# Hybrid attention and recurrence trunk on one core: the longest tile's scores map by map with an early first exponential, and the first tile's copies and squares in another order

## Chip, cores and metric

One core of a Trainium2 chip. The metric is the device time of one execution in microseconds (us); three runs of the kernel before are shown by their median. The engines are called PE (TensorE), VectorE (DVE in rows), ScalarE (ACT), POOL (GpSimd) and SP (the DMA queue's engine).

## What is computed

One layer of a streaming encoder: pre-RMSNorm, one input projection to eight groups of columns, differential attention (4 heads, two score maps of 64 dimensions each, ALiBi, block-causal mask) beside an HGRN2 recurrence (4 heads), gates, output projection, final RMSNorm; for 2,048 prompt frames and 64 sample frames with a cache of 128.

```python
def _diff_attend(q, k, v, q_pos, k_pos, lam, slopes):
    scores = jnp.einsum('bqhmd,bkhmd->bhmqk', q, k).astype(jnp.float32) * ATTN_SCALE
    ...
    scores = jnp.where(visible, scores + bias, -jnp.inf)
    p = jax.nn.softmax(scores, axis=-1)
    a = p[:, :, 0] - lam * p[:, :, 1]
    return jnp.einsum('bhqk,bkhe->bqhe', a.astype(v.dtype), v)
```

The index m of the einsum is the map: each head has two softmaxes, which are subtracted before the product with the values.

## The kernel before, in words

Four heads one after the other; in each, 17 tiles of 128 rows (t = 0 to 15 prompt, t = 16, called SAMPLE, the 64 sample rows). After the heads an output projection runs in a loop. All engines have their order written out by hand; each instruction waits on semaphores for exact counts (`need`, `apart`, `link`). There is no scheduler.

**PE** (`project`, `attend`, L540 to L700): in the step of tile t it projects tile t, columns b = 1 (recurrence) first and b = 0 (attention) after, each 8 pieces kt of three 128x512 matmuls (L563, high and low parts of x and of w). Between the pieces stands the attention of the tile before, t - 1: the scores, two matmuls for each unit of a chunk c (512 keys) and a map m (L685); at b = 0, kt = 2 the recurrence scores (L588, L592), which wait for `k_decayed` (VectorE) and `q_decayed` (POOL); at b = 0, kt = 6 the transposes of the recurrence columns. After the projection come the transposes of the combined scores (L626, wait for `combined`), the recurrence's output, the transposes of tile t's q and k (L664, L665, which wait for kn, `qk_nat`), and the products with the values (L635). The score banks qkb are two, used in turn: a unit waits until the unit two before it was read. The longest prompt tile, t = 15, has 2,048 keys, four chunks, so eight units; they stand in tile 16's step.

**VectorE** (DVE): for each unit it adds the bias and takes a running maximum in one pass (L1167, out to `scores`, maximum to `mxs`), chunk by chunk, map 0 and map 1 in turn; then both maxima are negated and scaled in one instruction (L1177, `nmx`, signal `neg_max`). In between stand `finish` of the tile before and `apply_decay` (L1196 `total`, L1197 `kq`). In the next tile's step follow `recurrence_columns` (L1129, L1130), `sum_scores` (L1091 and five level sums L1098) and `combine` (L1187 reciprocal, L1188, L1190, after `prob_ready`). In the first tile of head 0 it also makes the bias table between the scan of the recurrence (L1150) and `split_qk` (L1118, L1108, the low halves of q and k): two casts (L1074) and a pass over 2,048 columns (L1076).

**ScalarE** (ACT): `recurrence_columns` (L853 to L860) reads pab's bank 1, `softmax_exp` (L913) makes both exponentials, one for each map, `copy_recurrence` (L885 to L887: lf, qt, kt_), `attention_columns` (L837 to L845: qn, kn, vv, zz, ez, all from pab's bank 0), `copy_qk` (L903, L893), `decay_exp` (L922). In head 0 it also makes the input's high parts (`x_high`, L793) and each tile's sum of squares (`x_square`, L785). In tile 16's step it also converts the next head's weights to their high parts (`split_weights`, L806).

```python
                    recurrence_columns(h, t)
                    if first and t == 0:
                        x_high(1)
                        x_square(1)
                    if t == SAMPLE:
                        split_weights(h, 1, (6, 7))
                    if before:
                        softmax_exp(*before)
                    if first and t + 2 < NT:
                        x_square(t + 2)
```

**POOL**: in each step the exponents of the decays (`exponents`, thirteen instructions L1391 to L1397, after VectorE's scan), `head_scales`, its `apply_decay` (L1365, five of L1370, signal `q_decayed`) and the gates. In the first step `x_scale(1)` (L1304 to L1306, the row scale of tile 1, after `x_square(1)`) stands ahead of them; in tile 16's step eight pieces of the next head's low weights (L1324).

**SP** issues the DMAs in program order; in head 0 the load of a tile's rows waits for the square of the tile two before it, and the stores of kn and vv wait for `a_evac`.

Of the kernel before, what the change touches and what calls it, by code (L numbers as in the profile page):

```python
# [65 lines left out]
def chunks_of(t):  # L66
    k0, n = keys_of(t)
    return [(k0 + c, min(512, n - c), c) for c in range(0, n, 512)]
# [24 lines left out]
def hi_of(b, kt):  # L93

    return (0 if b else KT) + kt + 1


# [10 lines left out]
def build(nc, x_turned, norm_turned, x_prompt, x_sample, cache_k, cache_v, state_h, w_heads, lambda_qk, subln_g, rec_lb,  # L108
# [5 lines left out]
    with ctx:  # L114
# [59 lines left out]
        def raw_piece(weights, b, kt):  # L174
# [49 lines left out]
            pb_free=NT, z_ready=NT, gates=NT, rect_t=NT, qk_t=NT + 1, q_split=NT,  # L224
            t_evac=T_USES, qk_done=2 * NCH, kscore_done=2 * NT, qk_free=QK_USES, neg_max=NT, prob_ready=NT,
            combined=NCH, at_t=NCH, pv_done=NT, cum_ready=NT, dist_ready=NT, decay_ready=NT, k_decayed=NT,
# [43 lines left out]
        for t in range(NT):  # L270
            t_use["rec", t] = len(t_use)
            if t > 0:
                for c in range(len(chunks_of(t - 1))):
                    t_use["at", t - 1, c] = len(t_use)
            t_use["qk", t] = len(t_use)
            if t == SAMPLE:
                t_use["cache", t] = len(t_use)
            for c in range(len(chunks_of(t))):
                for m in range(2):
                    qk_use["qk", t, c, m] = len(qk_use)  # L280
                    qk_index[t, c, m] = len(qk_index)
                at_index[t, c] = len(at_index)
            for part in range(2):
                qk_use["rec", t, part] = len(qk_use)
# [22 lines left out]
        def _(sp):  # L307
# [178 lines left out]
            for par in range(2):  # L486
                load_rows(0, par)
            need(sp, HEADS - 1, "neg_max", NT)
            sp.dma_start(gains[:, :], final_g.rearrange("(o d) -> o d", o=1).to_broadcast([P, D_MODEL])
# [37 lines left out]
        def _(pe):  # L527
# [144 lines left out]
            def qk_units(t):  # L672
                return [(c, m) for c in range(len(chunks_of(t))) for m in range(2)]

# [101 lines left out]
        def _(act):  # L776
# [132 lines left out]
            def softmax_exp(h, t):  # L909
                n = keys_of(t)[1]  # L910
                need(act, h, "neg_max", t + 1)
                for m in range(2):
                    last = F(scores[:, m, 0:n], scores[:, m, 0:n], ACT.Exp, bias=nmx[:, m:m + 1], scale=SCALE,  # L913
                             accum_out=sums[:, m:m + 1])
                last.then_inc(S["prob_ready"], 1)

            def decay_exp(h, t):
# [6 lines left out]
            def head(h, first):  # L924
                chain[0] = 0
                for t in range(NT):
                    before = (h, t - 1) if t > 0 else None if first else (h - 1, SAMPLE)
                    if t == SAMPLE:
                        split_weights(h, 1, range(6))
                    recurrence_columns(h, t)  # L930
                    if first and t == 0:
                        x_high(1)
                        x_square(1)
                    if t == SAMPLE:
                        split_weights(h, 1, (6, 7))
                    if before:
                        softmax_exp(*before)
                    if first and t + 2 < NT:
                        x_square(t + 2)
# [9 lines left out]
                    chunks = len(chunks_of(before[1])) if before else 0  # L949
                    attention_columns(h, t, lambda c: copy_weights(*before, (c,)) if c < chunks else None)  # L950
                    if t == SAMPLE:
# [55 lines left out]
        def _(dve):  # L1007
# [140 lines left out]
            def accumulate_decay(h, t):  # L1148
                need(dve, h, "t_evac", rec_use(h, t) + 1)
                v.tensor_tensor_scan(dd[:, NX - 1, :], ones[:, :], lf[:, :], 0.0, ALU.mult, ALU.add  # L1150
                                     ).then_inc(S["cum_ready"], 1)

            def biased_scores(h, t, before):


                chunks = chunks_of(t)
                if t == SAMPLE:
                    apply_decay(h, t)
                zero = SEQ - P - P * (t if t < PT else 1)
                for c, (_, w, off) in enumerate(chunks):  # L1160
                    for m in range(2):
# [22 lines left out]
            def combine(h, t, body):  # L1184

                need(dve, h, "prob_ready", t + 1)
                link(body, v.reciprocal(rsum[:, :], sums[:, :]))  # L1187
# [267 lines left out]
```

## Time and profile before

| | us |
|---|---|
| median of 3 runs (1520.49 to 1521.22) | 1520.91 |
| profiled execution, its own time | 1521.33 |
| span of the profiled execution | 1519.5 |
| PE busy (97% of the span) | 1480.6 |
| ScalarE busy (65%) | 988.6 |
| VectorE busy (58%) | 886.8 |
| POOL busy (45%) | 687.2 |

PE's share is so high that the other engines matter only where PE waits for one of them. A row of the timeline gives the start in us from the span's start, the duration, engine, line and operation, the tile written and the tiles read, and in brackets how long the engine stood idle before it and what ended that. A matmul's duration includes its way through the array, so matmuls overlap. PEclk is the clock that TensorE was granted, 1.00 being full speed.

### The profile page before, as it was taken

How to read it: one execution, taken by the hardware profiler on the slowest of the kernel's cores; microseconds unless marked ns; L12 is line 12 of the kernel's file. 1: busy time of each engine (PE TensorE's matmuls, PEld its weight loads, DVE VectorE, ACT ScalarE, POOL GpSimd, SP SyncE). 2: the span in 40 equal slices, each digit the busy share in tenths (PEclk: the TensorE clock that was granted, in tenths of full speed). 3: DMA queues.
4: the chain of work that ended last, by engine and by line, in shares of the span. 5: the costliest groups of instructions: out<-in, count | busy, mean ns of one | idle time of the engine just before them, and what ended most of it. 6: DMA issues, size and time to landing. Idle time of an engine off the chain costs nothing.

```text
span 1519.5 us, 26587 instructions
## 1 busy us (share of the span) xinstructions
PE 1480.6 (97%) x8212; PEld 1253.4 (82%) x8212; DVE 886.8 (58%) x2588; ACT 988.6 (65%) x2721; POOL 687.2 (45%) x1775
## 2 busy tenths in 40 slices
PE   7999999999999999999999999999999999999997
PEld 6788888877888888878888888778888888888886
DVE  6766667675555556575455566754555566732332
ACT  7888888786666666776666666866666767611211
POOL 5665554466454443575544443665544335500000
PEclk9999999999999999999999999999999999999999
DMA  7543333141432222214322222124322221243332
GB/s 288 189 152 127 126 126 123 62 176 50 158 129 70 70 71 66 62 48 162 130 70 70 71 70 66 65 64 144 129 71 70 70 67 41 84 156 134 124 124 69
DMA packets 75713, 157.32 MB, mean 104 GB/s; under 512 B 8576, under 2 KB 45824, under 8 KB 66880
## 3 DMA queue, kind: packets, MB, share of 16 engines
q1 hardware_dynamic: 75584, 155.75, 29.8%
q8 instruction: 63, 1.03, 0.3%
q14 instruction: 66, 0.54, 0.1%
HBM read 111.16 MB, written 44.56 MB: 102 GB/s over the span
## 4 chain that ended last, share of the span: by engine, by line
PE 83%; DVE 8%; ACT 3%; issue 3%; POOL 1%; SPq 1%; DMA 0%; DVEq 0%; POOLq 0%; ACTq 0%
PE pab L563 39%; PE qkb L685 8%; PE oar L635 8%; PE qkb L750 6%; PE pab L750 6%; PE qkb L592 4%; PE tb L626 4%; DVE scores L1167 2%; DVE masked L1098 1%; DVE kq L1197 1%; PE qkb L588 1%; PE oar L608 1%; PE oar L607 1%; PE oar L605 1%; PE tb L737 1%
## 5 line engine op out<-in xcount | busy, mean ns | idle before, releaser
L563 PE MATMUL pab<-w_hi,xr 128*128 128x512 f32 x2176 | 780.9, 402 | 0.5 <-POOL w_lo L1324 0.4
L563 PEld LDWEIGHTS pab<-w_hi,xr 128*128 128x128 f32 x2176 | 410.9, 189 | 80.5 <-ACT w_hi L806 0.9
L563 PE MATMUL pab<-w_lo,xr 128*128 128x512 f32 x1088 | 425.7, 391 | 0.0
L1391 POOL TENSOR_TENSOR dd<-dd 128x64 f32<-128x64 f32 x340 | 106.3, 313 | 505.1 <-DVE dd L1150 505.1
L563 PEld LDWEIGHTS pab<-w_lo,xr 128*128 128x128 f32 x1088 | 206.0, 189 | 33.3
L1118 DVE TENSOR_TENSOR q<-tb,q 64x128 fp32r<-64x128 f32 x136 | 39.3, 289 | 286.7 <-ACT kp L893 285.7
L685 PE MATMUL qkb<-kp,q 128*128 128x512 f32 (+3 forms) x656 | 186.1, 365 | 7.5 <-DVE mxs L1167 5.8
L913 ACT ACTIVATE scores<-scores,nmx 128x128 f32<-128x128 f32 (+16 forms) x136 | 156.6, 1160 | 13.7 <-DVE nmx L1177 13.7
L685 PEld LDWEIGHTS qkb<-kp,q 128*128 128x128 f32 x656 | 118.5, 188 | 48.0 <-issue 15.4
L635 PE MATMUL oar<-vv,at 128*128 128x128 f32 x1104 | 152.4, 277 | 0.0
L853 ACT ACTIVATE fb<-pab,nrs 128x256 f32<-128x256 f32 x68 | 32.3, 475 | 180.1 <-PE pab L563 180.1
L635 PEld LDWEIGHTS oar<-vv,at 128*128 128x128 f32 x1104 | 136.4, 192 | 2.6 <-ACT at L874 0.7
L1167 DVE CUSTOM_DVE_ANT_0 scores<-qkb,bias,mxs 128x512 f32<-128x512 f32 (+2 forms) x192 | 121.5, 646 | 12.2 <-DVE mxs L1167 5.4
L1167 DVE CUSTOM_DVE_ANT_0 scores<-qkb,bias 128x512 f32<-128x512 f32 (+4 forms) x136 | 84.7, 625 | 71.6 <-PE qkb L685 71.5
L1392 POOL TENSOR_TENSOR dd<-dd 128x64 f32<-128x64 f32 x340 | 104.6, 308 | 0.0
L874 ACT ACTIVATE at<-tb 128x512 f32<-128x512 f32 (+3 forms) x164 | 87.8, 535 | 24.3 <-PE tb L626 23.9
L1370 POOL TENSOR_TENSOR kq<-qt,xx 128x64 f32<-128x64 f32 x340 | 102.6, 335 | 0.0
L1190 DVE SCALAR_TENSOR_TENSOR scores<-scores,cneg 128x512 f32<-128x512 f32 (+4 forms) x164 | 100.6, 662 | 2.4
L1098 DVE TENSOR_TENSOR masked<-masked 128x64 f32<-128x64 f32 x340 | 89.0, 262 | 11.8 <-DVE masked L1091 0.2
L903 ACT ACTIVATE q<-tb 64x128 fp32r<-64x128 f32 x272 | 74.0, 272 | 28.3 <-PE tb L665 25.6
L626 PE MATMUL tb<-ident,scores 128*128 128x128 f32 x552 | 81.5, 274 | 6.4 <-DVE scores L1190 5.6
L1197 DVE TENSOR_TENSOR kq<-kt_,xx 128x896 f32<-128x896 f32 x68 | 85.4, 1256 | 0.0
(158 smaller groups left out, 2721.6 us busy)
## 6 DMA issues: line engine op xcount, KB each, us to landing
xr<-xs SPq DMA_DIRECT2D x51, 1024.0 KB, 5.3
xs<-xr SPq DMA_DIRECT2D x17, 1024.0 KB, 3.9
w_raw<-in_w_heads SPq DMA_DIRECT2D x48, 256.0 KB, 6.1
w_raw<-in_x_turned SPq DMA_DIRECT2D x17, 512.0 KB, 4.5
mix<-mx SPq DMA_DIRECT2D x68, 128.0 KB, 2.2
xr<-mix SPq DMA_DIRECT2D x17, 512.0 KB, 5.1
w_raw<-in_x_prompt SPq DMA_DIRECT2D x16, 512.0 KB, 3.9
scores<-in_x_prompt SPq DMA_DIRECT2D x16, 512.0 KB, 4.5
```

The source lines that it names most:

```text
L563: last = mm(pab[:, b, :], x, w[:, kt, 512 * b:512 * b + 512], start=(kt == 0 and part == 0 and w is w_hi), stop=(kt == KT - 1 and part == 1))
L626: last = tr(tb[0:n, u % 2, b:b + P], scores[:, 0, chunks[c][2] + b:chunks[c][2] + b + n], ident[:, :])
L635: last = mm(oar[:, 0, 0:VD], at[0:n, u % 2, b:b + P], vv[0:n, slot, :], start=(c == 0 and j == 0), stop=(c == len(chunks) - 1 and j == len ...
L685: last = mm(qkb[:, u % 2, 0:w], q2[:, m, part, :], kp[:, m, k0:k0 + w], start=(part == 0), stop=(part == 1))
L750: last = mm(bank[:, b, :], x, w[:, kt, 512 * b:512 * b + 512], start=(kt == 0 and part == 0 and w is w_hi), stop=(kt == KT - 1 and part == 1))
L913: last = F(scores[:, m, 0:n], scores[:, m, 0:n], ACT.Exp, bias=nmx[:, m:m + 1], scale=SCALE, accum_out=sums[:, m:m + 1])
L1098: summed = tt(late, late, level, ALU.add)
L1167: v.tensor_tensor_reduce(out=scores[:, m, off:off + w], in0=qkb[:, u % 2, 0:w], in1=bias[:, zero + off:zero + off + w], scale=1.0, scalar= ...
L1190: stt(scores[:, 0, off:off + w], scores[:, 1, off:off + w], cneg[:, 0:1], scores[:, 0, off:off + w], ALU.mult, ALU.add).then_inc(S["combin ...
L1370: last = g.tensor_tensor(ql[:, late:late + HP].rearrange("p (b r) -> p b r", r=s), *halves, ALU.mult)
L1391: g.tensor_tensor(o[:, :, 0, :], ref, c[:, :, 0, :], sub)
L1392: g.tensor_tensor(o[:, :, 1, :], c[:, :, 1, :], ref, sub)
```

## The change

`units_of` gives the units of a tile; for t = 15 all chunks of map 0 come first, then those of map 1. The score banks and the counts follow it. `softmax_signals` gives the count of `neg_max` and `prob_ready` after a tile, now one more from t = 15 on. VectorE has a pass of its own for that tile, `biased_scores_by_map`: each unit waits for the unit just before it (its maximum goes on from there), each map's maximum is negated as soon as its last chunk is in, and `finish` and `apply_decay` stay behind the second and the fourth unit. ScalarE has `softmax_map`: map 0's exponential ahead of `recurrence_columns` of tile 16, map 1's where both were. In the first step of head 0 ScalarE makes the attention columns ahead of the recurrence copies, and both squares after these.

```diff
+def units_of(t):
+    if t == SAMPLE - 1:
+        return [(c, m) for m in range(2) for c in range(len(chunks_of(t)))]
+    return [(c, m) for c in range(len(chunks_of(t))) for m in range(2)]
+def softmax_signals(t):
+    return t + 1 + (t >= SAMPLE - 1)
...
+            def softmax_map(h, t, m):
+                n = keys_of(t)[1]
+                need(act, h, "neg_max", t + 1 + m)
+                F(scores[:, m, 0:n], scores[:, m, 0:n], ACT.Exp, bias=nmx[:, m:m + 1], scale=SCALE,
+                  accum_out=sums[:, m:m + 1]).then_inc(S["prob_ready"], 1)
...
                     if t == SAMPLE:
                         split_weights(h, 1, range(6))
+                        softmax_map(h, t - 1, 0)
                     recurrence_columns(h, t)
                     if first and t == 0:
                         x_high(1)
-                        x_square(1)
+                        attention_columns(h, t, lambda c: None)
                     if t == SAMPLE:
                         split_weights(h, 1, (6, 7))
-                    if before:
+                    if t == SAMPLE:
+                        softmax_map(h, t - 1, 1)
+                    elif before:
                         softmax_exp(*before)
-                    if first and t + 2 < NT:
+                    if first and 0 < t < NT - 2:
                         x_square(t + 2)
...
-                    attention_columns(h, t, lambda c: copy_weights(*before, (c,)) if c < chunks else None)
+                    if first and t == 0:
+                        x_square(1)
+                        x_square(2)
+                    else:
+                        attention_columns(h, t, lambda c: copy_weights(*before, (c,)) if c < chunks else None)
...
+            def biased_scores_by_map(h, t, before):
+                zero = SEQ - P - P * t
+                chunks = chunks_of(t)
+                for i, (c, m) in enumerate(units_of(t)):
+                    _, w, off = chunks[c]
+                    u = qk_use["qk", t, c, m]
+                    need(dve, h, "qk_done", qk_index[t, c, m] + 1)
+                    if c > 0:
+                        need(dve, h, "qk_free", u)
+                    apart(dve)
+                    v.tensor_tensor_reduce(
+                        out=scores[:, m, off:off + w], in0=qkb[:, u % 2, 0:w],
+                        in1=bias[:, zero + off:zero + off + w], scale=1.0,
+                        scalar=(mxs[:, m, c - 1:c] if c else -3e38), op0=ALU.add, op1=ALU.max,
+                        accum_out=mxs[:, m, c:c + 1]).then_inc(S["qk_free"], 1)
+                    if c == len(chunks) - 1:
+                        need(dve, h, "qk_free", u + 1)
+                        ts(nmx[:, m:m + 1], mxs[:, m, c:c + 1], -SCALE, None, ALU.mult).then_inc(S["neg_max"], 1)
+                    if i == 1:
+                        finish(*before)
+                    if i == len(chunks) - 1:
+                        apply_decay(h, t)
```

How ScalarE's queue reads in the first step of head 0, before (w_raw is the tile's rows, squared in place; pab the projection; tb the transposes):

```order
L793 ACTIVATE xr<-w_raw,gn 128x128 x8
L785 ACTIVATE w_raw,xsq<-w_raw 128x1024 x2
L885 ACTIVATE lf<-tb,lbh 128x128
L886 ACTIVATE qt<-tb 128x128
L887 ACTIVATE kt_<-tb,lbh 128x128
L837 ACTIVATE qn<-pab,xrs 128x128
L838 ACTIVATE kn<-pab,xrs 128x128
```

and with the change, from the same place:

```order
L805 ACTIVATE xr<-w_raw,gn 128x128 x8
L849 ACTIVATE qn<-pab,xrs 128x128
L850 ACTIVATE kn<-pab,xrs 128x128
L854 ACTIVATE vv<-pab,xrs 128x128
L856 ACTIVATE zz<-pab,xrs 128x128
L857 ACTIVATE ez<-pab,nrs 128x128
L897 ACTIVATE lf<-tb,lbh 128x128
L898 ACTIVATE qt<-tb 128x128
L899 ACTIVATE kt_<-tb,lbh 128x128
L797 ACTIVATE w_raw,xsq<-w_raw 128x1024 x2
L915 ACTIVATE q<-tb 64x128 x4
```

The five copies from the projection moved ahead of the three recurrence copies, and the two squares behind both. VectorE's queue at tile 15 of a head, before, from the fourth unit on:

```order
L1167 ISA scores,mxs<-qkb,bias,mxs 128x512
L1167 ISA mxs 128x1
L1196 COPY total<-xx 128x1
L1197 TENSOR_TENSOR kq<-kt_,xx 128x896
L1167 ISA scores,mxs<-qkb,bias,mxs 128x512
```

and with the change:

```order
L1190 ISA scores,mxs<-qkb,bias,mxs 128x512
L1190 ISA mxs 128x1
L1197 TENSOR_SCALAR nmx<-mxs 128x1
L1249 COPY total<-xx 128x1
L1250 TENSOR_TENSOR kq<-kt_,xx 128x896
L1190 ISA scores,mxs<-qkb,bias 128x512
```

One more negation stands ahead of `apply_decay`; the fifth unit starts a maximum of its own. On PE, POOL and SP no instruction changes its place.

## Rows read from the trace of the kernel before

**Rows 1.** Who waited for whom, all engines, whole span; us in total, times, longest us

```profile
PE tb L626 <- DVE scores L1190: 5.6, 4, 1.5
DVE scores L1167 <- DVE mxs L1167: 5.4, 33, 0.2
...
PE tb L664 <- ACT kn L838: 5.1, 5, 4.1
```

**Rows 2.** Timeline, ScalarE, first tile

```profile
25.83 1.05 ACT L785 ACTIVATE w_raw<-w_raw 128x1024 f32<-128x1024 f32 x1
...
27.91 0.46 ACT L885 ACTIVATE lf<-tb,lbh 128x128 f32<-128x128 f32 x1
...
28.66 0.38 ACT L837 ACTIVATE qn<-pab,xrs 128x128 f32<-128x128 f32 x1
28.91 0.38 ACT L838 ACTIVATE kn<-pab,xrs 128x128 f32<-128x128 f32 x1
```

**Rows 3.** Timeline, PE, first tile

```profile
29.43 0.45 PE L664 MATMUL tb<-ident,qn 128*128 128x128 f32 x1 [4.14 <-ACT kn L838]
...
35.74 0.33 PE L685 MATMUL qkb<-kp,q 128*128 128x128 f32 x2
...
40.39 0.46 PE L588 MATMUL qkb<-kq 128*128 128x128 f32 x2 [0.62 <-issue]
```

**Rows 4.** Windows; length, then busy us (instructions) of PE, PEld, DVE, ACT, POOL, PEclk, DMA

```profile
25.30:28.30 3.00, 0.00 (x0) 0.00 (x0) 1.42 (x6) 3.00 (x9) 0.98 (x3) 0.99 0.73 300
28.40:35.10 6.70, 5.67 (x15) 4.54 (x16) 5.26 (x9) 3.29 (x13) 5.78 (x11) 0.50 0.74 254
```

**Rows 5.** Timeline, POOL, first tile

```profile
27.07 0.19 POOL L1304 TENSOR_SCALAR xms<-xsq 128x1 f32<-128x1 f32 x1 [3.16 <-ACT w_raw L785]
...
27.99 0.23 POOL L1306 TENSOR_SCALAR nrs<-xrs 128x1 f32<-128x1 f32 x1
...
30.63 2.36 POOL L1391 TENSOR_TENSOR dd<-dd 128x64 f32<-128x64 f32 x1
...
35.48 0.41 POOL L1397 TENSOR_TENSOR dd<-dd 128x128 f32<-128x128 f32 x1
...
37.85 2.44 POOL L1370 TENSOR_TENSOR kq<-qt,xx 128x64 f32<-128x64 f32 x5
```

**Rows 6.** Timeline, VectorE, first tile

```profile
30.55 2.29 DVE L1076 SCALAR_TENSOR_TENSOR bias<-bias 128x2048 f32<-128x2048 f32 x1
...
33.68 0.59 DVE L1108 TENSOR_TENSOR kp<-tb,kp 64x128 fp32r<-64x128 f32 x2
```

**Rows 7.** Timeline, VectorE, head 0, tile 15 finished in tile 16's step

```profile
320.79 0.15 DVE L1196 COPY total<-xx 128x1 f32<-128x1 f32 x1
...
326.22 0.44 DVE L1177 TENSOR_SCALAR nmx<-mxs 128x2 f32<-128x2 f32 x1
...
331.96 0.16 DVE L1187 RECIPROCAL rsum<-sums 128x2 f32<-128x2 f32 x1
```

**Rows 8.** Timeline, POOL, the same stretch

```profile
320.77 10.93 POOL L1324 TENSOR_TENSOR w_lo<-w_raw,w_hi 128x512 fp32r<-128x512 f32 x8
```

**Rows 9.** Timeline, ScalarE, the same stretch

```profile
321.74 0.47 ACT L853 ACTIVATE fb<-pab,nrs 128x256 f32<-128x256 f32 x1 [1.09 <-PE pab L563]
...
326.70 2.01 ACT L913 ACTIVATE scores<-scores,nmx 128x2048 f32<-128x2048 f32 x1 [1.29 <-DVE nmx L1177]
...
330.59 0.19 ACT L913 ACTIVATION_READ_ACCUMULATOR scores<-scores,nmx 128x1 f32 x1
```

**Rows 10.** Timeline, PE, the same stretch

```profile
323.83 1.37 PE L685 MATMUL qkb<-kp,q 128*128 128x512 f32 x4 [0.99 <-DVE mxs L1167]
...
333.31 1.29 PE L626 MATMUL tb<-ident,scores 128*128 128x128 f32 x8 [1.53 <-DVE scores L1190]
```

**Rows 11.** Timeline of the setup, VectorE, then POOL

```profile
22.67 0.15 DVE L1054 TENSOR_SCALAR lam<-lam 128x1 f32<-128x1 f32 x1
...
21.97 0.98 POOL L1346 IOTA at<- 128x1024 int32 x1
```

More of the change, by code:

```diff
@@ L224, in build @@
             pb_free=NT, z_ready=NT, gates=NT, rect_t=NT, qk_t=NT + 1, q_split=NT,
-            t_evac=T_USES, qk_done=2 * NCH, kscore_done=2 * NT, qk_free=QK_USES, neg_max=NT, prob_ready=NT,
+            t_evac=T_USES, qk_done=2 * NCH, kscore_done=2 * NT, qk_free=QK_USES, neg_max=NT + 1, prob_ready=NT + 1,
             combined=NCH, at_t=NCH, pv_done=NT, cum_ready=NT, dist_ready=NT, decay_ready=NT, k_decayed=NT,
@@ L277, in build @@
                 t_use["cache", t] = len(t_use)
+            for c, m in units_of(t):
+                qk_use["qk", t, c, m] = len(qk_use)
+                qk_index[t, c, m] = len(qk_index)
             for c in range(len(chunks_of(t))):
-                for m in range(2):
-                    qk_use["qk", t, c, m] = len(qk_use)
-                    qk_index[t, c, m] = len(qk_index)
                 at_index[t, c] = len(at_index)
@@ L487, in _ @@
                 load_rows(0, par)
-            need(sp, HEADS - 1, "neg_max", NT)
+            need(sp, HEADS - 1, "neg_max", NT + 1)
             sp.dma_start(gains[:, :], final_g.rearrange("(o d) -> o d", o=1).to_broadcast([P, D_MODEL])
@@ L672, in qk_units @@
             def qk_units(t):
-                return [(c, m) for c in range(len(chunks_of(t))) for m in range(2)]
+                return units_of(t)
             def qk(h, t, c, m):
@@ L910, in softmax_exp @@
                 n = keys_of(t)[1]
-                need(act, h, "neg_max", t + 1)
+                need(act, h, "neg_max", softmax_signals(t))
                 for m in range(2):
@@ L1159, in biased_scores @@
                 zero = SEQ - P - P * (t if t < PT else 1)
+                if t == SAMPLE - 1:
+                    biased_scores_by_map(h, t, before)
+                    return
                 for c, (_, w, off) in enumerate(chunks):
@@ L1184, in combine @@
             def combine(h, t, body):
-                need(dve, h, "prob_ready", t + 1)
+                need(dve, h, "prob_ready", softmax_signals(t))
                 link(body, v.reciprocal(rsum[:, :], sums[:, :]))
```

## The prediction

> **What bounds the kernel now.** I read four views, in this order. The waits of the whole span say what TensorE (PE), the engine that is nearly always busy, stands still for: 5.6 us in four waits for the combined scores at L626, one in each head, and 5.1 us for the key columns kn at L664, of which 4.1 us are a single wait [rows 1]. The change works on exactly these two. The timeline of the first tile, engine by engine, shows the 4.1 us wait and what follows it [rows 2 to 6]. The clock in the windows view shows what PE's standing still did to it [rows 4]. The timeline where head 0's last prompt tile (t = 15, 2,048 keys) is finished under tile 16's projection shows one of the four waits [rows 7 to 11]. The question in both places is the same: what ends the next wait, once this one is gone?
>
> **First tile, what gets earlier.** ScalarE runs the squares of tiles 1 and 2 from 25.83 to 27.91, then three recurrence copies, and takes up the attention columns at 28.66 [rows 2]. Now the five column copies come first. Each takes 0.25 us of the queue (28.66 to 28.91), so kn starts at 26.08 in place of 28.91, 2.83 us earlier, and PE's transposes start at 26.6 in place of 29.43 [rows 2, 3]. The recurrence copies follow at 25.83 + 5 x 0.25 = 27.08, 0.83 us earlier than 27.91. The squares follow at 27.83, 2.0 us later than 25.83, and copy_qk behind them where it was (the same instructions stand ahead of it).
>
> **First tile, what PE does with it.** Tile 1's projection starts at about 26.9. Fifteen matmuls stand ahead of tile 0's first scores at 35.74; they take 6.0 us now, nearly all at half clock [rows 3, 4], so some 3.4 us at full clock: PE is at the scores at 30.3. They need the low key halves from VectorE, which end at 33.68 + 0.59 = 34.27 now [rows 6]. VectorE's queue there (scan, two casts, the 2,048 wide bias pass at 30.55, the low halves) starts from kt_, 0.83 us earlier, so they end at 33.4. PE waits from 30.3 to 33.5 where it waited at 26 to 29. The next 4.0 us of work (35.74 to 40.39 less the 0.62 idle [rows 3]) then bring it to the recurrence scores at 37.5, where it must wait again: L588 starts at 40.39, 0.1 us after POOL's last q_decayed product (37.85 + 2.44) [rows 3, 5]. So PE's 2.8 us are worth nothing by themselves; **the end of this stage is set by POOL**.
>
> **First tile, POOL.** POOL's queue has x_scale(1), three small instructions, ahead of tile 0's exponents, and it waits for tile 1's square. They run from 27.07 to 28.22 now [rows 5], before kt_ is written at 28.7 and the scan behind it can start [rows 2]; that is why they cost nothing. With the square 2.0 us later they start at 29.07 and would end at 30.2, while the scan now starts at 27.9. And the bias pass then lies across them: VectorE starts it at 30.55, and a POOL product issued at 30.63 took 2.36 us, to 32.99, until that pass was over [rows 5, 6]. Now the pass starts some 0.8 to 0.9 us earlier, at about 29.7, and ends at 31.9, with two of the scale instructions held behind it. They need 0.9 us after that (1.15 for all three, less the first), so the exponents start at 32.7. After the held one, ten of the thirteen exponent instructions took 2.9 us (32.99 to 35.89 [rows 5]); thirteen take 3.7, and end at 36.4: 0.5 us later than 35.89. Bounds: if all three get through ahead of the pass, thirteen exponents from 32.0 end at 35.7, -0.2 us. If none does, and VectorE's kq product takes its turn ahead of POOL's first product (the queue is free for it, as tile 0's scores are done early), +0.7 and +0.4: 1.1 us. I take +0.6, the held case with a little of the turn. ScalarE's exponential, POOL's products and PE's L588 move with it, and PE is dense behind L588, so it reaches the end in full. On SP's queue the stores of kn and vv go out some 2.8 us earlier, and the load of tile 3's rows, which waits for the square, goes out at about 29 in place of behind them; its square is two tiles away: nothing.
>
> **Last prompt tile, four times.** The scores of map 0 are now the first four units, its maximum is negated after them, and its exponential (2.01 us [rows 9]) goes ahead of tile 16's recurrence columns. Map 0's negation falls at about 320.9, the exponential at 321.1 to 323.1, and the columns that began at 321.74 begin 1.4 us later. They and two weight splits were over 1.29 us before 326.70 [rows 9], so even the splits now end by 326.8, when VectorE is only just through its negation [rows 7]: hidden. The second exponential then ends at 328.8 in place of 330.78 [rows 9]. Who was waiting for it? Not VectorE: it reaches the reciprocal, which needs both exponentials, at 331.96 [rows 7], 1.2 us after they are done, straight from its own queue of level sums, which run between POOL's eight weight splits (320.77 to 331.70 [rows 8]). PE's wait of 1.53 us to 333.31 [rows 10] hangs on that queue. The two us gained on ScalarE are slack. **Gain: nothing.**
>
> What it adds on VectorE: one more negation, and a wait for the maximum of the unit just before at six of the eight units; that wait is 0.2 us at most, 0.16 us on average where it shows [rows 1]. Two fall where VectorE is late: PE's last unit starts 0.12 to 0.2 us later than it does in the block at 323.83 [rows 10], which 1.53 us of PE's wait cover. On VectorE the last negation of 128x2 took 0.44 us [rows 7], held by a POOL split. It is now 128x1. A 128x1 tensor_scalar at 22.67 took 0.15 us while POOL's table write ran from 21.97 to 22.95, and a 128x1 copy at 320.79 took 0.15 us under a split [rows 7, 8, 11]. I take these: the new negation costs 0.2 us, the kq product behind it is held by the split of 320.77 anyway, and at the end 0.3 us of negation go and 0.1 to 0.2 us of waits come, rounded off by the turns of POOL's splits. **Sum per head: 0.** Bounds: -0.3 us if the shorter negation carries through; if the negation is held like the 128x2 one, kq misses a turn, PE's last two units come 1.4 us later (1.53 us of cover left just enough) and VectorE catches up only when POOL's splits end at 331.7: the combination then comes about 0.3 us later. Over four heads, -1.2 to +1.2 us.
>
> The Trainium skill says in VectorE: DVE Perf Modes (Mode 2x_2P) that a one-source instruction takes the second read port only where its outermost non-unit dimension is even, or odd and equal; and in SBUF - State Buffer (Who interferes with whom) that such an instruction is fully blocked by GpSimd. By it 128x2 is held and 128x1, which has no such dimension, need not be. [...]
>
> **The sum.** 0.6 + 4 x 0 = +0.6 us. On the profiled execution (1521.33 us, span 1519.5) that gives 1521.9; it is 0.4 us above the median of 1520.91, on which I forecast **1521.5**. A measurement of this kernel can tell about 0.2%, 3.0 us, from no change.
>
> **Rivals.**
> *The waits named are the bound, and go.* If the exponential were what VectorE waits for, up to 5.6 us go, and if POOL is not held in the first tile, 2.8 us: 1520.9 - 8.4 = 1512.5; half of it, 1516.7, is past the mark too. For it: PE does wait, at these places. Against: 331.96 against 330.78, and L588 0.1 us behind POOL. Chance 0.09.
> *The clock falls in the new gaps.* PE's clock was granted in full until some 3 us after its last transpose at 25.3 and was then at the lower level (1.2 of 2.4 GHz) from about 28.3 to 35.1 [rows 3, 4]. That cost nothing, because POOL was later still. Now there are two gaps: 30.3 to 33.5, and 37.5 to 41.0. A fall late in the second one meets dense work with nothing to hide it. Once PE was busy again it stayed low for 5.7 us (29.43 to 35.1), which loses 2.9 us: 1521.5 + 2.9 = 1524.4, slower by more than the mark. It decides if the fall comes in the second gap, before L588. For it: in the gap of 4.14 us it fell after 3.0 us [rows 3, 4], and 3.5 us is longer than that. Against: three transposes alone stood just ahead of that gap, the new ones have dense matmuls on both sides, and a fall in the first gap is made up in the second. Chance 0.14.
> *The order of POOL and VectorE falls the other way* (all bounds together): 1519.5 to 1523.2, both within 0.2%. This is inside the forecast, which has 0.77.
>
> **Numbers.** Low end: -1.2 for the heads and -0.2 for the first tile, 1519.5. High end: the clock's 1524.4. It leaves out the first rival and little else. Faster 0.09, within 0.2% 0.77, slower 0.14.
>
> **What would show it.** Right: L664 no longer waits 4 us; a wait of about 3 us stands at L685 in the first tile and one of about 3 us at L588; the last exponent instruction of tile 0 ends at 36 to 37, L588 starts at 40.5 to 41.5; one of the x_scale instructions lasts some 2 us. In each head ScalarE's second exponential ends 2 us earlier and VectorE's reciprocal does not move by more than 0.3 us; the four waits at L626 keep 5 to 6 us. Wrong: the reciprocal moves earlier, L588 starts before 40.2, a 128x1 negation lasts over 0.4 us, or the clock shows the lower level after 41 us.

## The result, and the profile after

The changed kernel takes **1523.58 us** in the median of 18 runs (1520.87 to 1524.29); the kernel before took 1520.73 beside it, in 18 runs (1520.16 to 1522.7). The ratio is 1.0016, interval 1.0009 to 1.0023. That is 2.9 us more, just inside the 0.2% mark (3.0 us), and above the forecast of 1521.5 by 2.1 us. The profiled execution took 1523.64 us, with a span of 1521.9 us (1519.5 before).

The waits of PE over the whole span (us in total, times, longest us) answer to [rows 1]:

```profile
PE qkb L600 <- DVE kq L1250: 5.1, 15, 0.5
PE tb L638 <- DVE scores L1243: 4.8, 5, 1.3
PE qkb L697 <- DVE mxs L1190: 4.4, 8, 0.8
PE qkb L600 <- issue: 3.4, 2, 3.3
...
PE tb L676 <- ACT kn L850: 2.3, 5, 1.3
...
PE qkb L697 <- DVE q L1144: 1.4, 1, 1.4
```

The single wait of 4.1 us for kn is 1.3 us now. In its place stand 1.4 us ahead of the first scores and 3.3 us ahead of the first recurrence scores (L600; L588 before). The waits for the combined scores (L638, L626 before) are each 0.2 to 0.3 us shorter than before; the fifth is a new one of 0.16 us.

PE in the first tile (start, duration, in brackets the idle time before it), answering to [rows 3]:

```profile
24.38 0.30 PE L668 MATMUL tb<-ident,nb 128*128 128x128 f32 x1 [0.99 <-DVE nb L1156]
...
26.21 0.30 PE L676 MATMUL tb<-ident,qn 128*128 128x128 f32 x1 [1.31 <-ACT kn L850]
...
33.10 0.41 PE L697 MATMUL qkb<-kp,q 128*128 128x128 f32 x2 [1.40 <-DVE q L1144]
...
40.48 0.76 PE L600 MATMUL qkb<-kq 128*128 128x128 f32 x2 [3.26 <-issue]
41.03 2.23 PE L604 MATMUL qkb<-kq 128*128 128x64 f32 x10
...
50.46 0.30 PE L676 MATMUL tb<-ident,qn 128*128 128x128 f32 x1 [0.25 <-ACT kn L850]
```

The transposes start at 26.21 in place of 29.43, and yet L600 starts at 40.48, where L588 started at 40.39. POOL shows why, answering to [rows 5]:

```profile
28.72 0.57 POOL L1357 TENSOR_SCALAR xms<-xsq 128x1 f32<-128x1 f32 x1 [5.21 <-ACT w_raw L797]
29.38 2.62 POOL L1358 TENSOR_TENSOR xrs<-xms,half 128x1 f32<-128x1 f32 x1
32.08 0.23 POOL L1359 TENSOR_SCALAR nrs<-xrs 128x1 f32<-128x1 f32 x1
...
35.54 0.40 POOL L1450 TENSOR_TENSOR dd<-dd 128x128 f32<-128x128 f32 x1
37.22 0.72 POOL L1418 TENSOR_TENSOR kq<-qt,xx 128x256 f32<-128x256 f32 x1 [1.28 <-ACT xx L941]
37.90 2.47 POOL L1423 TENSOR_TENSOR kq<-qt,xx 128x64 f32<-128x64 f32 x5
```

The second scale instruction works on one number in each partition and lasts 2.62 us (0.56 before): VectorE's bias pass, 29.28 to 31.57 here, lies across it. The exponents stand behind it.

What the forecast did not have is in the windows view (length, then busy us and instructions of PE, PEld, DVE, ACT and POOL, then PEclk):

```profile
26.50:29.90 3.40, 3.40 (x10) 2.64 (x9) 2.23 (x4) 3.39 (x11) 1.09 (x2) 0.50 0.83 331
29.90:40.20 10.30, 5.91 (x27) 4.32 (x25) 6.85 (x18) 5.48 (x16) 8.94 (x21) 1.00 0.34 113
40.20:47.00 6.80, 6.52 (x22) 5.78 (x23) 4.98 (x16) 4.54 (x15) 2.69 (x6) 0.50 0.37 154
```

The clock falls twice. The fall at 26.5 costs nothing, since PE waits again at 33.1 and 40.5. The fall at 40.2 comes at the end of the 3.26 us gap, and PE has 6.5 us of dense work at the lower level (1.2 GHz) until 47.0, when the clock is granted in full again. The kernel before was at full clock in the same stretch and put 39 matmuls through it against 22:

```profile
40.20:47.00 6.80, 6.61 (x39) 5.65 (x39) 5.64 (x18) 5.86 (x19) 3.04 (x8) 1.00 0.37 154
```

**The account of the profiled execution.** The setup ended 0.39 us earlier (transposes of the recurrence at 24.38 against 24.77), which is the execution's, not the change's. From there to the first recurrence scores it is 16.10 us against 15.62: +0.48. The combined scores of head 0 begin to be transposed at 336.38 against 333.31 [rows 10], +3.07; less 0.09 at L600, +2.98 came in between. It came at once: PE transposes tile 1's q and k at 50.46 (above), and before at

```profile
47.31 0.30 PE L664 MATMUL tb<-ident,qn 128*128 128x128 f32 x1 [0.25 <-ACT kn L838]
```

which is +3.15 with the same wait ahead of both, so 3.06 us were lost in the stretch that holds the 6.8 us at the lower clock. From head 0's end the difference shrinks to 2.4 us at the end of the span. So: -0.4 + 0.5 + 3.0 - 0.7 = +2.4. The last term has no cause shown: in the trace of the first tile's part alone (below), whose heads are as before, the difference also shrinks, from +2.8 at tile 1 to +2.4.

In head 0 the times of VectorE and ScalarE answer to [rows 7 and 9]. PE's first scores of tile 15, which come ahead of all of them, start at 318.95 here and at 315.83 before, 3.12 us later:

```profile
324.14 0.15 DVE L1197 TENSOR_SCALAR nmx<-mxs 128x1 f32<-128x1 f32 x1
...
329.56 0.15 DVE L1197 TENSOR_SCALAR nmx<-mxs 128x1 f32<-128x1 f32 x1
...
335.03 0.16 DVE L1240 RECIPROCAL rsum<-sums 128x2 f32<-128x2 f32 x1
```

```profile
324.33 2.01 ACT L933 ACTIVATE scores<-scores,nmx 128x2048 f32<-128x2048 f32 x1 [0.57 <-DVE nmx L1197]
...
329.86 2.01 ACT L933 ACTIVATE scores<-scores,nmx 128x2048 f32<-128x2048 f32 x1
...
331.75 0.20 ACT L933 ACTIVATION_READ_ACCUMULATOR scores<-scores,nmx 128x1 f32 x1
```

Take 3.12 off: the second exponential ends at 328.83 where it ended at 330.78, 1.95 us earlier, and the reciprocal is at 331.91 where it was at 331.96. The gain on ScalarE is all there, and nobody takes it.

### The profile page after: what moved, and what is told of

Its sections match the earlier page's. It is cut to its first block and busy times, and to the rows that moved or that the text cites. A ratio compares the mean times of both kernels' runs of the same rounds, so it can differ in the third digit from the quotient of the medians.

```text
span 1521.9 us, 26591 instructions
## 1 busy us (share of the span) xinstructions
PE 1482.0 (97%) x8212; PEld 1254.5 (82%) x8212; DVE 885.7 (58%) x2592; ACT 986.9 (65%) x2721; POOL 686.2 (45%) x1775
## 5 line engine op out<-in xcount | busy, mean ns | idle before, releaser
L575 PEld LDWEIGHTS pab<-w_lo,xr 128*128 128x128 f32 x1088 | 206.2, 190 | 33.1
L697 PE MATMUL qkb<-kp,q 128*128 128x512 f32 (+3 forms) x656 | 186.3, 365 | 9.4 <-DVE mxs L1190 4.4
L697 PEld LDWEIGHTS qkb<-kp,q 128*128 128x128 f32 x656 | 118.4, 188 | 50.2 <-DVE q L1144 11.9
L925 ACT ACTIVATE scores<-scores,nmx 128x128 f32<-128x128 f32 (+15 forms) x128 | 140.6, 1108 | 8.6 <-DVE nmx L1230 8.6
L1220 DVE CUSTOM_DVE_ANT_0 scores<-qkb,bias 128x512 f32<-128x512 f32 (+4 forms) x128 | 79.2, 621 | 66.9 <-PE qkb L697 66.6
L1220 DVE CUSTOM_DVE_ANT_0 scores<-qkb,bias,mxs 128x512 f32<-128x512 f32 (+3 forms) x168 | 104.2, 633 | 9.9 <-DVE mxs L1220 3.6
L638 PE MATMUL tb<-ident,scores 128*128 128x128 f32 x552 | 81.6, 274 | 5.4 <-DVE scores L1243 4.8
```

What stands on the lines that cost most here:

```text
L575: last = mm(pab[:, b, :], x, w[:, kt, 512 * b:512 * b + 512], start=(kt == 0 and part == 0 and w is w_hi), stop=(kt == KT - 1 and part == 1))
L697: last = mm(qkb[:, u % 2, 0:w], q2[:, m, part, :], kp[:, m, k0:k0 + w], start=(part == 0), stop=(part == 1))
L1220: v.tensor_tensor_reduce(out=scores[:, m, off:off + w], in0=qkb[:, u % 2, 0:w], in1=bias[:, zero + off:zero + off + w], scale=1.0, scalar= ...
```

## The experiments

Twelve kernels, each in 11 runs, in four groups with the kernel before beside them (median 1521.19, 1521.44, 1521.29 and 1521.07). Differences are of medians, against the group's own kernel before. The 95% interval of each ratio is 0.0009 to either side, 1.4 us, so that of these differences only +1.9 (twice) and -1.9 are clear of zero, and -1.4 and +1.3 touch it; what a smaller one means has to come from the traces.

| kernel | median (range) | difference |
|---|---|---|
| first tile only | 1523.08 (1521.28 to 1525.21) | +1.9 |
| by map only | 1521.04 (1520.85 to 1521.35) | -0.2 |
| change, gap ahead of L600 filled | 1521.81 (1521.27 to 1523.77) | +0.6 |
| change, scales late | 1521.46 (1520.27 to 1524.22) | +0.3 |
| the change again | 1523.32 (1522.1 to 1525.26) | +1.9 |
| scales late and gap filled | 1520.94 (1520.35 to 1522.77) | -0.5 |
| by map, level sums split | 1521.14 (1520.57 to 1522.59) | -0.3 |
| before, level sums split | 1522.09 (1521.14 to 1524.19) | +0.7 |
| recurrence first, all gaps filled | 1519.86 (1519.28 to 1520.49) | -1.4 |
| before, gap filled | 1522.63 (1521.27 to 1524.34) | +1.3 |
| by map, exponentials back | 1521.08 (1520.73 to 1522.05) | -0.2 |
| recurrence first, nothing filled | **1519.14** (1518.67 to 1521.13) | **-1.9** |

### Which half of the change costs?

The first-tile part alone, and the by-map part alone:

```diff
# first tile only: the by-map order and the two exponentials undone
-    if t == SAMPLE - 1:
-        return [(c, m) for m in range(2) for c in range(len(chunks_of(t)))]
...
-                        softmax_map(h, t - 1, 0)
```

```diff
# by map only: ScalarE's order of the first step as before
                     if first and t == 0:
                         x_high(1)
-                        attention_columns(h, t, lambda c: None)
+                        x_square(1)
...
-                    if first and 0 < t < NT - 2:
+                    if first and t < NT - 2:
                         x_square(t + 2)
...
```

> Only the first tile's reordering, the heads as before. Theory (POOL's late row scale costs about 0.5 us and PE's clock falls in the new gap before L588, another 2.5 to 3 us): the median is 2.8 to 3.8 us above the kernel before, and where the profile's clock falls, it falls between 37 and 41 us. Rival 1 (most of the loss is spread over the four heads): at most 1 us above before. Rival 2 (the loss comes with the combination of both parts): between the two.

> Only the longest tile by map, the first tile as before. Theory (ScalarE's early exponential is slack; VectorE's own queue sets the combination): 0 to -0.8 us against the kernel before, VectorE's reciprocal within 0.3 us of where it stood relative to PE's scores, the four waits for the combined scores still 4.5 us or more. Rival (the heads cost): +1 us or more. Rival (the heads gain and the first tile hides it): -2 us or less.

Measured: +1.9 us (ratio 1.0011, interval 1.0002 to 1.0020) and -0.2 us (0.9998, 0.9989 to 1.0007). The sum, +1.7, stands beside +2.9 and +1.9 for the whole change in two sets of runs. The first lies above one and the second holds it, so the cost lies in the first tile as far as 1.4 us can tell; the trace of the by-map kernel is never more than 0.3 us off that of the kernel before. I had expected +2.8 to +3.8 for the first tile's part; the clock fell where I expected it, but the median came out lower. The trace of the first-tile kernel repeats the picture, the fall after the gap included:

```profile
40.32 0.76 PE L598 MATMUL qkb<-kq 128*128 128x128 f32 x2 [3.26 <-issue]
```

```profile
39.60:46.50 6.90, 6.18 (x21) 5.47 (x22) 5.41 (x18) 4.98 (x16) 3.13 (x7) 0.51 0.37 152
```

The two kernels with the new first tile spread over 3 to 4 us from run to run; by map only spreads over 0.5 us, but the kernel before beside it over 1.9 (33 runs), and in another group over 3.2.

### Is it the clock, or POOL?

Two edits to the changed kernel. One fills the gap ahead of L600 with 13 matmuls into a free score bank, whose result is overwritten. The other puts POOL's scales of tile 1 behind tile 0's exponents. A third does both, with 8 matmuls.

```diff
# fill
+                    if b == 0 and kt == 2 and first and t == 1:
+                        u = qk_use["rec", 0, 0]
+                        need(pe, h, "qk_free", u - 1)
+                        for _ in range(13):
+                            mm(qkb[:, u % 2, :], xr[:, slot, 0, 0, :], w_hi[:, 0, 0:512], start=True, stop=True)
                     if b == 0 and kt == 2 and before:
                         rec_scores(*before)
# scales late
-                    if first and t == 0:
-                        x_scale(1)
...
                     exponents(h, t)
+                    if first and t == 0:
+                        x_scale(1)
```

> The changed kernel with thirteen matmuls of 512 columns, whose result is overwritten, in PE's gap ahead of the first recurrence scores, one time in the whole execution. They need about 3.0 us at full clock, the gap is 3.3 us. Theory (the clock's fall in that gap is what costs): the clock stays at the upper level there and the median comes 2 to 3.2 us below the changed kernel, that is within 0.8 us of the kernel before. Rival (what costs is POOL or the heads): the same time as the changed kernel within 0.5 us, or slower.

> The changed kernel with POOL's row scale of tile 1 moved behind tile 0's thirteen exponents, where POOL waits 1.28 us for ScalarE anyway. Theory: the exponents end about 1.3 us earlier than in the changed kernel, L600 starts 1.2 us earlier, PE's gap there shrinks from 3.3 to about 2 us, the clock holds in most executions: 2.5 to 4 us below the changed kernel, about 1 us below the kernel before (1519.3 to 1520.3). Rival (POOL's late scale is not what L600 waits for): no change against the changed kernel.

> The changed kernel itself once more, so that it shares the runs of the kernel before with its variants. Expected: 1.8 to 3 us above before, spread over some 3 us, as often as the clock falls in the second gap.

> Row scale of tile 1 behind the exponents, and eight matmuls of 512 columns (1.8 us at full clock) in the gap of 2.1 us that is left ahead of the first recurrence scores. Theory (the two costs, POOL's order and the clock, are separate and add): the clock no longer falls near 40 us and the median is 0.5 to 1.2 us below the kernel before, with a spread of 1.5 us or less. Rival (the clock falls for another reason than the gap): a fall near 40 us as with the late scale alone, and the same median as that, some 0.3 us above before.

**Filled gap:** L605 starts at 40.76, as late as L600 after the change, but the clock holds behind it, and the difference falls from some +1.9 to +0.6. Ten of its eleven runs took 1522.53 us or less, ten of the change's eleven 1523.06 or more. What is left is in size POOL's term, but within the noise of a median, and the profiled execution took 1522.53: from L605, +0.4 against the kernel before, it loses another 0.9 us over tiles 1 to 4, most of it in longer waits for kn and kq, with the clock held. What causes these I do not know.

```profile
40.76 0.46 PE L605 MATMUL qkb<-kq 128*128 128x128 f32 x2 [0.37 <-issue]
```

```profile
30.20:50.00 19.80, 17.79 (x92) 14.39 (x91) 12.25 (x34) 13.90 (x45) 14.64 (x38) 1.00 0.32 115
```

**Scales late:** the last exponent starts at 34.30 in place of 35.54 and the scales after it take their normal time.

```profile
34.30 0.40 POOL L1450 TENSOR_TENSOR dd<-dd 128x128 f32<-128x128 f32 x1
34.79 0.19 POOL L1357 TENSOR_SCALAR xms<-xsq 128x1 f32<-128x1 f32 x1
35.06 0.59 POOL L1358 TENSOR_TENSOR xrs<-xms,half 128x1 f32<-128x1 f32 x1
```

L600 comes at 39.41, which is 15.03 us after the setup's transposes against 16.10, so POOL's order does set its start; but it stands behind a gap of 2.10 us, and the clock still falls:

```profile
40.50:43.90 3.40, 3.40 (x12) 2.82 (x12) 2.55 (x10) 3.11 (x11) 1.35 (x4) 0.50 0.65 267
```

The median is +0.3, but single runs reach from 1520.27 to 1524.22; I had expected about -1 with the clock held. The two together give -0.5 (interval of the ratio 0.9990 to 1.0008, no change shown), with eight of eleven runs at or under 1521.5. In the profiled execution of that kernel the clock fell at 32.5, in the gap ahead of the first scores (3.03 us here), and the fill, queued behind the late projection, ran from 40.19 to 42.03, ahead of the scores instead of in a gap: to fill one gap does not keep the clock from falling in another.

**The change again** shows that the place of the fall is not the kernel's alone: with the same gap of 1.30 us ahead of L676 the clock held there, PE waited 3.01 us ahead of the first scores and 1.67 us ahead of L600,

```profile
33.13 0.41 PE L697 MATMUL qkb<-kp,q 128*128 128x128 f32 x2 [3.01 <-DVE q L1144]
...
40.52 0.46 PE L600 MATMUL qkb<-kq 128*128 128x128 f32 x2 [1.67 <-issue]
```

and the two stretches at the lower level were

```profile
34.70:38.10 3.40, 3.40 (x10) 2.62 (x9) 1.45 (x5) 2.05 (x4) 2.13 (x6) 0.50 0.00 0
...
41.50:44.90 3.40, 3.40 (x12) 2.89 (x12) 2.69 (x10) 3.35 (x12) 1.51 (x4) 0.51 0.54 224
```

Against the kernel before, 3.4 us at half clock behind L600 cost 1.6 us by the time of tile 1's transposes, the 6.8 of the first trace 3.1. That is about the spread of the runs in size, though the change has only these two traces and every other kernel one.

### Is the clock's fall free in the kernel before?

```diff
                     else:
+                        for _ in range(16):
+                            mm(qkb[:, 0, :], xr[:, 0, 0, 0, :], w_hi[:, 0, 0:512], start=True, stop=True)
                         transpose_qk(h, t)
```

> The kernel before with 16 matmuls of 128x512 (3.6 us by the rows) in TensorE's gap of 4.1 us ahead of the transposes of the first tile; their result is overwritten. My theory: the fall of the clock at 28.3 to 35.1 lies ahead of GpSimd's chain, which sets the first recurrence scores, so that it cost nothing; the clock now stays up there, and the time is within 0.3 us of the kernel before. The rival, that the slow stretch costs in the kernel before as it does in the changed one: about 2 us faster, 1519.

Measured: +1.3 us (ratio 1.0009, 1.0000 to 1.0018); this missed my expectation. The interval only just reaches one. Its profiled execution is one of only two of the eleven under 1522; it took 1521.27 us and shows what I expected: full clock throughout, and L588 where it was.

```profile
40.25 0.46 PE L588 MATMUL qkb<-kq 128*128 128x128 f32 x2 [1.94 <-issue]
```

```profile
24.00:50.00 26.00, 21.64 (x109) 17.41 (x110) 17.48 (x50) 20.54 (x68) 16.80 (x40) 1.00 0.42 163
```

So in this execution the early fall of the kernel before proves free, as forecast. But eight of the eleven runs lie between 1522.4 and 1522.9, and no trace shows one of them. The gap ahead of L588 grew from 0.62 to 1.94 us, since PE is not held up by a low clock any more, and a fall behind that gap, as behind the 2.10 us gap of the late scales, would cost about 1.6 us. The mean granted clock that is on record for every run fits: 0.998 in the two runs under 1522, 0.997 in the eight, 0.996 in the slowest (1524.34). A stretch of 3.4 us at half clock takes 0.001 off that mean. So these executions most likely had such a stretch; where it lay is argued, not shown.

### Is the early exponential slack?

One kernel keeps the by-map scores and puts both exponentials back behind the short tile's columns. Two others change what VectorE does ahead of the combination: the level sums' second part goes between the second and third chunk, so that the reciprocal comes sooner; once in the by-map kernel, once in the kernel before.

```diff
# exponentials back
-                        softmax_map(h, t - 1, 0)
                     recurrence_columns(h, t)
...
+                        softmax_map(h, t - 1, 0)
                         softmax_map(h, t - 1, 1)
# level sums split
-                    if before:
+                    if t == SAMPLE:
+                        sum_scores(*before, (0,))
+                        combine(*before, h, lambda: sum_scores(h, SAMPLE - 1, (1,)))
+                    elif before:
                         sum_scores(*before)
                         combine(*before, h)
```

> The kernel with the by-map scores alone (first tile as before), and both exponentials of the longest tile put back behind the short tile's columns, so that only scores and negations are by map. My theory: the early exponential ends into slack, since the reciprocal waits for VectorE's level sums; the time is that of the by-map kernel within 0.3 us, 1521.0 to 1521.4. The rival, that the early exponential pays for the two more negations and halves of the scores: at least 1 us slower, 1522 or more.

> By map, the first tile as before; in tile 16's step VectorE makes the first part of the level sums, then the first two chunks of the combination, then the second part of the sums, then the other two chunks. Theory (VectorE's queue of level sums, not the exponential, sets the wait at L626; the early exponential is slack that this order can use): about 0.8 us less in each head, the median 2 to 4 us below the by-map kernel. Rival (the combination cannot start earlier, for the exponential or POOL's splits): within 0.5 us of it.

> The same order of VectorE's sums and combination in the kernel before, where both exponentials come late. Theory: here the exponential is what the combination waits for (it ends 1.2 us before the old start of the combination and 1.5 us after the new place), so about half the gain of the by-map kernel with this order, 0.5 to 2 us below before. Rival (map by map is worth nothing even then): the same gain as with it.

Putting the exponentials back changes nothing that can be measured (1521.08 against 1521.04, each 0.2 under its kernel before): with the reciprocal in its place above, the early exponential ends into slack. With the sums split the order of waiting turns round. In the kernel before, VectorE now stands idle for the exponential:

```profile
331.50 0.17 DVE L1190 RECIPROCAL rsum<-sums 128x2 f32<-128x2 f32 x1 [1.53 <-ACT scores L913]
```

and in the by-map kernel it does not:

```profile
330.09 0.15 DVE L1239 RECIPROCAL rsum<-sums 128x2 f32<-128x2 f32 x1
```

So the early exponential can be of use only with that order: the by-map kernel is 0.9 us below the other by their medians, which the noise does not settle, and its trace gains about 0.3 us in each of heads 1 to 3, where the other's gains nothing. Yet it is no faster than with the sums whole; I had expected 2 to 4 us less for the one, and 0.5 to 2 us less than the kernel before for the other, which came out at +0.7. PE's wait for the combined scores falls from 1.3 to 0.38 us, and two others come, the first for the second part of the sums, the second 14 us later:

```profile
333.28 1.29 PE L638 MATMUL tb<-ident,scores 128*128 128x128 f32 x8 [0.38 <-DVE scores L1244]
334.99 0.46 PE L617 MATMUL oar<-vr,masked 128*128 128x128 f32 x2 [0.42 <-DVE masked L1122]
...
349.36 0.46 PE L600 MATMUL qkb<-kq 128*128 128x128 f32 x2 [1.39 <-issue]
```

In the kernel before, that last one is 0.17 us. The wait of 0.42 us comes in each of the four heads and takes back half of the gain. The one of 1.39 us, at tile 16's recurrence scores, comes only after head 0 (0.20 us after head 2), and makes head 0 a small loss.

### A version that beats both

If POOL sets the start of the recurrence scores, it should be given its input first. In the first step ScalarE now makes the recurrence copies, then the attention columns, then the squares; and POOL's scales stay behind the exponents. Once with the gaps filled (8, 4 and 10 matmuls), once without.

```diff
# against the changed kernel; "scales late" as above
                     if first and t == 0:
                         x_high(1)
+                        need(act, h, "head_set", 1)
+                        copy_recurrence(h, t)
                         attention_columns(h, t, lambda c: None)
...
-                    if t == 0:
-                        need(act, h, "head_set", 1)
-                    copy_recurrence(h, t)
+                    if not (first and t == 0):
+                        if t == 0:
+                            need(act, h, "head_set", 1)
+                        copy_recurrence(h, t)
```

In the first of these texts "head 1" and "head 0" stand for tile 1 and tile 0.

> The changed kernel with GpSimd's scales of head 1 behind head 0's exponents, the recurrence's pass copied ahead of the attention's columns in the first step, and matmuls whose results are overwritten in the gaps of TensorE at the start (8, 4 and 10 of 128x512). The two parts of my theory (GpSimd's chain sets the first recurrence scores; the fall of TensorE's clock costs about 3 us behind it): the first recurrence scores start at 38.0 to 38.5 instead of 39.4, the granted clock stays up behind them, and the time is 1519.5 to 1520.5, 1 to 2 us under the kernel before. The rival, that the start is already made up elsewhere (GpSimd or the columns' copy late next): the time is that of the version with late scales and one filled gap, 1520.9 to 1521.5.

> The filled recurrence-first version without its 22 matmuls: late scales and the recurrence's pass ahead of the columns, and nothing in TensorE's gaps. The first recurrence scores start at 38.1 to 38.4, since GpSimd's chain ended at 38.03 there and the matmuls of the last gap ran to 38.9. If order alone did it (theory A) the time is 1519.3 to 1520.0 in every execution. If the matmuls held the clock (theory B, mine) the granted clock falls in some executions, and they spread from about 1519.3 up to 1522.5, with a median of 1520.3 to 1521.5.

Measured: -1.4 us filled (ratio 0.9991, 0.9982 to 1.0), and **-1.9 us unfilled** (0.9989, 0.9980 to 0.9998), 1519.14 us, 4 us below the change as made. Of the two theories, order alone (A) is nearly right, and mine (B) was wrong in the main: nine of the eleven runs lie between 1518.67 and 1519.33. The two others took 1520.92 and 1521.13, about 2 us more. Their mean granted clock is 0.996, and that of eight of the nine 0.997 or 0.998, so something like theory B's fall (no trace of those) seems to happen still at times. The filled version has none of these, but none under 1519.28 either: its matmuls ran to 38.87, past POOL's chain, and the recurrence scores started there and not at 38.0 to 38.5. The unfilled kernel's POOL and PE:

```profile
28.23 2.36 POOL L1447 TENSOR_TENSOR dd<-dd 128x64 f32<-128x64 f32 x1
...
33.08 0.39 POOL L1453 TENSOR_TENSOR dd<-dd 128x128 f32<-128x128 f32 x1
...
36.42 1.68 POOL L1426 TENSOR_TENSOR kq<-qt,xx 128x64 f32<-128x64 f32 x5
```

```profile
24.51 0.30 PE L668 MATMUL tb<-ident,nb 128*128 128x128 f32 x1 [0.98 <-DVE nb L1159]
...
27.03 0.30 PE L676 MATMUL tb<-ident,qn 128*128 128x128 f32 x1 [2.00 <-ACT kn L850]
...
38.20 0.46 PE L600 MATMUL qkb<-kq 128*128 128x128 f32 x2 [1.37 <-issue]
```

From the setup's transposes to L600 it is 13.69 us against 15.62 before: 1.93 us less, and the median is 1.93 us less (that both digits agree is chance, given the noise). In this execution PE's clock fell at 27.3 to 30.7, where POOL covers it, and not again. The kernel differs from the change in two places, POOL's scales and ScalarE's copies; the first alone brought L600 1.1 us forward (39.41), the two together 1.2 us more. ScalarE's copies without the late scales were not tried.

## Why the prediction was right and where not

The time lies in the range because the range ended at the price of a rival, and "within 0.2%" held by 0.2 us only, which is luck. The terms one by one:

- **First tile, kn and PE.** Right. The columns come some 3 us earlier, PE's transposes too, and PE's time goes into the gaps ahead of L697 and of the recurrence scores. The expected 3 us at the scores was 1.4, because the clock fell at 26.5 and PE arrived at 31.7, not 30.3; in the second trace of the change it arrived at 30.1 and waited 3.0.
- **First tile, POOL, +0.6.** Right: +0.48. The bias pass held one scale instruction for 2.62 us. The last exponent ended at 35.94, a hair below the 36 to 37 given; the whole setup was 0.39 us earlier in this execution, and with that added it is at 36.33, where the sum had 36.4. From there it went as before.
- **Heads, 4 x 0.** Right, within the bounds: the by-map part alone gives -0.2 for all four. The reciprocal moved by 0.05 us, the second exponential came 1.95 us earlier (2 given). The four waits for the combination kept 4.6 us of 5.6, a little under the 5 to 6 given; PE's wait at the second half of the scores (0.99 us before, 0.82 and 0.29 now) took some of that.
- **The 128x1 negation.** Right. All eight took 153 to 155 ns, in head 0 too, where POOL's splits run. With the rule cited from the Trainium skill, VectorE: DVE Perf Modes (Mode 2x_2P), this trace agrees.
- **The clock: the step that failed.** The sum put the clock's fall at nothing. The rival "the clock falls in the new gaps" had 0.14, and it is what happened, in both traces of the change and in that of its first-tile part. Its mechanism and its price were right (2.9 us given; 3.1 between the first recurrence scores and tile 1's transposes in one trace, 1.6 in the other), its chance was not. The prediction's own sign of being wrong, "the clock shows the lower level after 41 us", came in all three traces. "Against: ... the new ones have dense matmuls on both sides" was no protection: the gap of 3.26 us ahead of L600 had such work on both sides, and the clock fell at its end. And "a fall in the first gap is made up in the second" is true for the first, but does not stop another one. The total, 1523.58, lies at 0.7 of the way from the forecast to that rival's 1524.4. It is a term of the sum, about +2, that I kept out of the sum.

## What to carry to other kernels

Where one engine's wait is removed and another engine still sets the end of the stage, the idle time only moves, and it may move to a worse place: an idle gap of TensorE early in a stage gets its slow clock over with under cover, the same gap just ahead of dense work does not. So look for the chain that releases the *last* wait of the stage and give that chain its input first; here this turned +2 to +3 us into -1.9 with the same instructions. A spread from run to run of 3 or 4 us, where most runs of the kernel before lie within 1, is a hint that the clock falls in some place that counts, and a reason to look at the clock of each run.

## What the hardware did that I had not expected

- The clock fell at 26.5 after PE had stood idle for only 1.31 us, and in another execution of the same kernel, with a gap of 1.30 us, it did not. At about the place of the first recurrence scores it fell about 1 us after gaps of 2.10 and 1.67 us (scales late, the change again), and it held behind gaps of 1.37 and 1.94 us, and of 1.31, 1.62 and 1.85 us in three kernels whose first tile is as before (both with the level sums split, and the one with the exponentials back).
- In "before, level sums split", it fell at 351.0 to 354.4, in the middle of the kernel, some 1.6 us after a gap of 1.39 us at 349.41. The by-map kernel with the same gap at 349.36 held it.
- Filling the gap of the kernel before with matmuls made it slower by 1.3 us in the median, though its trace, one of the two fastest runs, shows no step that came later.
- A POOL instruction on 128x1 took 2.62 us in place of 0.56 across a VectorE pass of 2.29 us with two inputs, and so in all four traces of kernels with the new first tile and the scales ahead of the exponents: its own size did not limit how long it was held.
